# First tile's later queries passed through DRAM, and the second group's stages started at pick 16 instead of pick 50

**Trace summary.** One profiled execution on the slowest core, in us unless ns is written; L12 is line 12 of the kernel. 1 busy time (PEld: TensorE's weight loads), 2 busy tenths in 40 slices (PEclk: granted clock), 3 DMA queues, 4 the chain that ended last, 5 costly groups with the idle time before them and its releaser, 6 DMA issues.

```text
span 3574.4 us, 32133 instructions
## 1 busy us (share of the span) xinstructions
PE 3041.4 (85%) x8978; PEld 1555.5 (44%) x8978; DVE 2637.2 (74%) x6158; ACT 827.2 (23%) x2063; POOL 2275.3 (64%) x1942
## 2 busy tenths in 40 slices
PE   7897698899987898887997985458899898889887
PEld 4665344566654443333443421135544344544332
DVE  2218878786678888877998898877766778775566
ACT  2112232422122322142221211124420014430000
POOL 0006643676557667887877667776677666677775
PEclk9898897767999999998998988779999999989998
DMA  6359987999989999999999999999999999999999
GB/s 156 101 163 367 376 289 224 336 365 372 378 326 384 365 392 358 368 355 360 380 388 407 407 363 364 353 391 338 343 392 409 409 409 410 357 374 391 409 409 377
DMA packets 426294, 1261.58 MB, mean 353 GB/s; under 512 B 61063, under 2 KB 106791, under 8 KB 426106
## 3 DMA queue, kind: packets, MB, share of 16 engines
q0 software_dynamic: 276480, 1006.76, 73.6%
q1 hardware_dynamic: 141701, 247.01, 20.1%
q10 hardware_dynamic: 7936, 5.77, 0.5%
HBM read 1230.09 MB, written 29.29 MB: 352 GB/s over the span
## 4 chain that ended last, share of the span: by engine, by line
PE 44%; DMA 17%; POOL 13%; DVE 11%; issue 9%; ACT 2%; another core or an unknown queue 2%; SPq 1%; ACTq 0%; POOLq 0%; DVEq 0%
PE pY L1724 12%; DMA vbuf<-in_peer_v_dram,idx 9%; PE pb L1592 8%; POOL ubuf L980 7%; POOL vbuf L992 6%; PE pb L1346 5%; PE pb L1697 4%; DVE ubuf L2408 4%; PE pb L1610 4%; DMA ubuf<-in_peer_u_dram,idx 3%; PE pb L1681 2%; DMA R<-in_w_in_dram 2%; PE pb L1638 2%; DVE acc L2429 1%
## 5 line engine op out<-in xcount | busy, mean ns | idle before, releaser
L980 POOL DMA_INDIRECT ubuf<-in_peer_u_dram,idx x1088 | 1288.1, 1184 | 867.7 <-issue 298.1
L2408 DVE CUSTOM_DVE_ANT_0 ubuf<-ubuf,hnf 128x1024 f32<-128x1024 f32 x946 | 1141.3, 1221 | 283.1 <-DMA ubuf<-in_peer_u_dram,idx 262.4
L992 POOL DMA_INDIRECT vbuf<-in_peer_v_dram,idx x832 | 984.0, 1183 | 420.0 <-issue 215.6
L1724 PE MATMUL pY<-vbuf,dg 128*128 128x512 f32 (+1 forms) x1952 | 1019.9, 655 | 226.9 <-DMA vbuf<-in_peer_v_dram,idx 172.2
L1724 PEld LDWEIGHTS pY<-vbuf,dg 128*128 128x128 f32 (+1 forms) x1952 | 362.7, 199 | 695.5 <-issue 429.5
L2429 DVE SCALAR_TENSOR_TENSOR acc<-vbuf,gw,acc 128x1024 f32<-128x1024 f32 x344 | 441.8, 1284 | 73.6 <-DMA vbuf<-in_peer_v_dram,idx 64.6
L1697 PE MATMUL pb<-R 128*128 128x512 f32 x1024 | 457.1, 596 | 5.7 <-ACT R L1977 5.3
L1592 PE MATMUL pb<-R 128*128 128x256 f32 (+2 forms) x1152 | 364.7, 478 | 13.9 <-DMA R<-in_w_in_dram 9.6
L1697 PEld LDWEIGHTS pb<-R 128*128 128x128 f32 x1024 | 196.2, 192 | 252.5 <-issue 251.2
L1592 PEld LDWEIGHTS pb<-R 128*128 128x128 f32 x1152 | 223.6, 195 | 153.4 <-issue 96.3
L1638 PE MATMUL pb<-R 128*128 128x256 f32 (+2 forms) x768 | 250.0, 482 | 9.6 <-DMA R<-in_w_query_dram 8.9
(11 more groups left out here) (260 smaller groups left out, 2689.9 us busy)
## 6 DMA issues: line engine op xcount, KB each, us to landing
R<-in_peer_v_dram SPq DMA_DIRECT2D x128, 512.0 KB
R<-in_w_in_dram SPq DMA_DIRECT2D x12, 2048.0 KB
R<-in_w_in_dram SPq DMA_DIRECT2D x24, 1024.0 KB
R<-in_w_query_dram SPq DMA_DIRECT2D x24, 1024.0 KB
ubuf<-in_peer_u_dram,idx POOLq DMA_INDIRECT x1088
vbuf<-in_peer_v_dram,idx POOLq DMA_INDIRECT x832
R<-in_w_out_dram SPq DMA_DIRECT2D x12, 1024.0 KB
R<-in_x_prompt_dram SPq DMA_DIRECT2D x16, 512.0 KB, 9.7
```

Of the source, the lines that this page charges most:

```text
L980: pool.indirect_dma_start(out=ubuf[:, n % RING, :], out_offset=None, in_=peer_u[0], in_offset=bass.IndirectOffsetOnAxis(ap=idx[:, t % NI, ...
L992: pool.indirect_dma_start(out=vbuf[:, v % RING, :], out_offset=None, in_=peer_v[0], in_offset=bass.IndirectOffsetOnAxis(ap=idx[:, t % NI, ...
L1724: ins = pe.matmul(pY[0:rows, half, :], dg[:, CPE[m] % RDG, 0:rows], vbuf[:, v % RING, half * 512:(half + 1) * 512], start=first, stop=(t ! ...
L2408: dve.tensor_tensor_reduce(ubuf[:, n % RING, :], ubuf[:, n % RING, :], hn, 1.0, 0.0, ALU.mult, ALU.add, dots[:, q % 2, n % GRP:n % GRP + 1 ...
```

**Starting point.**

- time, median of 3 runs: 3577.88 us (3560.91 to 3583.18)
- profiled execution, its time and span: 3576.21 us, 3574.4 us
- TensorE (PE) matmuls busy: 3041.4 us, 85%
- VectorE (DVE) busy: 2637.2 us, 74%
- GpSimd (POOL) busy: 2275.3 us, 64%
- ScalarE (ACT) busy: 827.2 us, 23%
- DMA, mean over the span: 353 GB/s, 1261.58 MB

**Task.**

```python
def merge_and_ffn(x, pool_out, attn_out, gate_a, gate_b, ...):
    mixed = sigmoid(gate_a) * (pool_out @ w_branch_pool) + sigmoid(gate_b) * (attn_out @ w_branch_attn)
    h = x + mixed @ w_out
    hn = rmsnorm(h, norm_ffn_g)
    return h + peer_ffn(hn, ...)

def peer_chunk(xc, w_query, sub_keys, peer_u, peer_v):       # xc: 128 rows of 1024
    q = (xc @ w_query).reshape(C, 8, 2, 128)                 # 8 heads, two halves
    s = einsum('chpd,hpnd->chpn', q, sub_keys)               # scores against 128 keys each
    s1, i1 = top_k(s[:, :, 0], 16); s2, i2 = top_k(s[:, :, 1], 16)
    top_s, pos = top_k(all sums s1 + s2, 16)                 # 16 experts per head: 128 picks per row
    idx = expert numbers of pos; g = softmax(top_s)
    a = gelu(einsum('cd,chkd->chk', xc, peer_u[idx]))
    return einsum('chk,chkd->cd', g * a, peer_v[idx])
```

**Change tried.** For group 0, heads 1 to 7 of tile 0 are no longer scored from `qTp`: they are stored to DRAM with tile 1's (head 0 still goes directly), and loaded and scored by a schedule of their own, `choose_rest`, spread over picks 0 to 54; heads 2 to 7 are finished in pairs. The copy of a later product then waits for the stores alone. The remaining query products of group 0 are spread over picks 0 to 16 and the second group's stages over picks 16 to 280. Tile 1's choice moves from picks 52..108 to 60..140. The third group and the rate at which `peer_v` rows are taken are not touched.

```diff
-            for k, stage in enumerate(CHOICE):
+            for k, stage in enumerate(CHOICE if g or not hh else ()):
                 for x in stage:
                     put(at + npc + 1 + k + w * (k > 0), x, tiles[0], hh, *((1,) if x in ("fin_a", "fin_b") else ()))
...
+    def choose_rest():
+
+        t = FIRST[0]
+        slots = [[("q_load", (t, 1))], [(x, (t, 1)) for x in CHOICE[0]], [("top_a", (t, 1)), ("q_load", (t, 2))],
+                 [("top_b", (t, 1))] + [(x, (t, 2)) for x in CHOICE[0]],
+                 [("fin_a", (t, 1, 1)), ("gexp", (t, 1)), ("q_load", (t, 3))], [("fin_b", (t, 1, 1))]]
+        for e in range(2, PH):
+            slots.append([("top_a", (t, e))])
+            if e % 2 and e + 1 < PH:
+                slots[-1].append(("q_load", (t, e + 1)))
+            slots.append([("top_b", (t, e))])
+            if e + 1 < PH:
+                slots[-1] += [(x, (t, e + 1)) for x in CHOICE[0]]
+            if e % 2:
+                if e + 2 < PH:
+                    slots[-1].append(("q_load", (t, e + 2)))
+                slots.append([("fin_a", (t, e - 1, 2)), ("gexp", (t, e - 1)), ("gexp", (t, e))])
+                slots.append([("fin_b", (t, e - 1, 2))])
+        return slots
...
-    GROUP_AT = [(0, 50), (50, 280), (281, 600)]
-    CHOOSE_AT = {1: (52, 108), 3: (282, 364), 4: (416, 492), 6: (602, 690), 7: (718, 836), 8: (840, 940)}
+    GROUP_AT = [(0, 16), (16, 280), (281, 600)]
+    CHOOSE_AT = {0: (0, 54), 1: (60, 140), 3: (282, 364), 4: (416, 492), 6: (602, 690), 7: (718, 836), 8: (840, 940)}
...
     for t in CHOOSE_AT:
-        spread(choose(t), *CHOOSE_AT[t])
+        spread(choose(t) if t != FIRST[0] else choose_rest(), *CHOOSE_AT[t])
...
+    def stored_tiles(g, e):
+
+        return GROUPS[g] if g == 0 and e else GROUPS[g][1:]
...
                 def q_rows(g, e):
-                    for i in GROUPS[g][1:]:
+                    for i in stored_tiles(g, e):
...
                 def s_mm(t, e):
-                    if t == FIRST[g]:
+                    if (t, e) not in LN:
...
                 def q_cp(g, e):
                     if e >= 2:
-                        act.wait_ge(s_d, SN[FIRST[g], e - 2] + 1)
+                        if (FIRST[g], e - 2) not in LN:
+                            act.wait_ge(s_d, SN[FIRST[g], e - 2] + 1)
                         act.wait_ge(q_st[e % 2], 16 * QST[g, e - 2])
...
                 def q_load(t, e):
-                    for par in range(2):
-                        act.wait_ge(q_st[par], 16 * QST[TG[t], PH - 2 + par])
+                    if t == FIRST[0]:
+                        act.wait_ge(q_st[e % 2], 16 * QST[0, e])
+                    else:
+                        for par in range(2):
+                            act.wait_ge(q_st[par], 16 * QST[TG[t], PH - 2 + par])
```

More of the change, by code:

```diff
@@ L587, in build @@
     assert [args for args in SN if args in LN] == list(LN)
-    QST = {(g, e): sum(PH // 2 * (NTL[f] - 1) for f in range(g)) + (e // 2 + 1) * (NTL[g] - 1)
+    def stored_tiles(g, e):
+        return GROUPS[g] if g == 0 and e else GROUPS[g][1:]
+    QST = {(g, e): sum(len(stored_tiles(f, k)) for f in range(g + 1) for k in range(e % 2, PH if f < g else e + 1, 2))
            for g in range(GN) for e in range(PH)}
```

**Estimate beforehand.** Limits alternate: DMA full in the first fifty picks, then TensorE in the second group's projections. 26 us off slow picks, less some 5 us of new traffic and query waits, net about 22 us: 3556 us, range 3522 to 3590.

**Effect.** Change in run time: +0.69%.

| | before | after |
|---|---|---|
| median of 21 runs each | 3579.05 us (3560.91 to 3595.53) | 3603.25 us (3583.51 to 3618.10) |
| ratio, 95% interval | | 1.0069 (1.0049 to 1.0089), about 25 us |
| profiled execution, span | 3574.4 us | 3598.0 us |
| PE, DVE, POOL, ACT busy | 3041.4, 2637.2, 2275.3, 827.2 us | 3051.4, 2632.5, 2270.3, 813.3 us |
| moved by DMA | 1261.58 MB | 1263.42 MB |

A forecast was written before the change was run, and what follows sets the result against it.

The forecast's parts named there:

- a shift of traffic: First picks: the earlier weight loads take DMA time these picks must share, but were counted as no new traffic.
- strongest way to slower: Seven reloaded heads stop PE and ACT 8 us each, 56 us against 26 gained, ending near 3608 us; slower by over 1%: 0.15.
- forecast gain: Second group spread over 264 picks, not 230: 26 us from the slow picks, bound near 35 us; net about 22 us.
- the slow picks: The 44 picks after the first 52, 177 us in all: from 4.0 to about 3.4 us each.
- the fast picks 16 to 50: Among the first 52 picks, 2.5 us each with DMA full: their TensorE holes were to take second-group work.
- two chosen 40 us stretches: Profile windows in the first fifty picks, PE busy 21.6 to 23.1 of 40 us: holes of 17 + 18 us.
- the products would nearly fit there: Picks 0 to 16: remaining query products, some 40 us of PE, about what sixteen picks take at 2.5 us.

**Why the prediction was wrong.**

**Main cause of the loss.** The change starts the second group's stages at the very pick at which the first group's last query product is done. The second group's loads can't be issued before that product, as their weights take the place of the query weights, so 4 MB of weights, a row of ones and the input rows meet the stages that want the input rows. The 64 sample rows, queued behind the weights, landed 20.7 us after their issue; ScalarE waited 9.3 and 19.1 us for input rows, and with it, in program order, VectorE and the gathers: eight picks took 48.1 us, where the kernel before took 17.5 us for the same picks. With only the order of these loads turned round, the start left where it was, those eight picks took 31.3 us and the time fell from 1.0069 to 1.0013 of the kernel before; on one chip, and with four places for the products in both, the turned order took 3590.62 us against 3602.63. With the second group started at pick 32, which gives the loads 16 picks, the time was 1.0015 and the eight picks took 16.3 us. So, as measured, 12 us (the pair on one chip, with an interval of 4 to 20) to 20 us (the difference of the two ratios, from two sets of runs, and no surer) of the 25 are this order of loads.

**What the prediction did not charge: the lead of the loads.** It counted the earlier weight loads as a shift of traffic, and they did add no bytes. But in the kernel before the weights were issued 33 us ahead of the pick at which the group starts; the change cut that to nothing. The prediction's strongest way to slower was another wait, eight microseconds for each reloaded query. That did not come about as a sum: the four runs that carried the reloads but had the loads in time, or the old start, came to 0.9995, 1.0013, 1.0015 and 1.0040 of the kernel before, not to the 1.008 and more that this way would have cost.

**Where the forecast gain went.** The other step that failed is the size of the gain: the slow picks were to fall from 4.0 to about 3.4 us, 26 us in all, because the second group is spread over 264 picks in place of 230. Less than half of it is there once the loads have time. With the second group's start moved from pick 50 to 32 and nothing else, the changed kernel went from 3608.20 to 3596.89 us, 11 us (4 to 19 by the spread of the runs), and picks 16 to 280 from 814.3 to 801.3 us. With the start at pick 16 and the input rows first they took 804.2 us, against 815.7 before. The rest of the change takes this back: with the old start it costs 14 us (1.0040). So even with the input rows loaded first and four places for the products in place of two the time was only level with before (0.9995, interval 0.9966 to 1.0023). The slow stretch itself hardly got quicker; it moved. The first third of the second group's plan, of before and then of after (from pick 24 on):

```profile
413.80:694.20 280.40, 236.16 (x713) 116.70 (x714) 211.95 (x590) 86.30 (x198) 131.26 (x114) 0.86 0.84 285
```

```profile
388.10:675.70 287.60, 249.27 (x757) 122.42 (x755) 207.99 (x606) 84.42 (x201) 139.54 (x120) 0.89 0.83 282
```

It takes 280 us with 78 picks and 285 GB/s before, 288 us with 82 picks and 282 GB/s after, 3.6 and 3.5 us a pick: the gathers are held back nearly as much as ever. The prediction took the fast picks 16 to 50 as a place with holes in it and did not charge them for the work moved there. They took 81.3 us before, and the row of that stretch says what they were:

```profile
332.50:413.80 81.30, 65.84 (x191) 36.77 (x190) 73.94 (x253) 24.08 (x51) 64.02 (x56) 0.86 1.00 374
```

The DMA is full, at 374 GB/s, and TensorE idle for 15.5 us in all, not the 35 that two chosen 40 us stretches, one of them mostly ahead of pick 16 and one running past pick 50, had suggested. After the change the same 34 picks took 141.0 us, and still 123.3 with the loads turned round: 18 of the 60 us more are the order of the loads, the other 42 are the slow stretch under other picks. What was lost came back later: picks 64 to 280 took 625.7 us against 685.7, as they now had less of the second group among them. With the loads turned round, picks 16 to 64 lost 47 us and picks 64 to 280 gave back 59. So here, where TensorE and the DMA take turns as the limit, the moved work was paid where it arrived and returned where it left, with some 11 us to the good. From these pairs the loss adds up to 15 to 23 of the 25 us: 14 for the rest of the change, 12 to 20 for the order of the loads, less the 11 of gain; each of the three is unsure by some 8 us.

**Picks 0 to 16.** That the products would nearly fit there was right: 48.9 us against 41.8. In both kernels the DMA was full there, at 409 and 410 GB/s, and moved 20.0 MB against 17.2. Of the 2.8 MB more, 1.2 are query weights, stores and reloads, which at 409 GB/s are 3 of the 7 us; the other 1.6 MB are gathers, one more of each kind started ahead of pick 16, and why these picks waited for them is not shown. ScalarE's wait of 15.3 us for query stores was not the reason by itself: with four places for the products it was 6.9 us, and pick 16 still started at 340.7 us.

**What stays open.** With the second group left at pick 50 and the rest of the change kept, the time was 1.0040 (1.0014 to 1.0067), though its trace was only 5.9 us behind at pick 280; no run tells what the rest is. Behind pick 280 the dot products took 2405.5 us in the trace of before and 2414.9 to 2438.6 in those of the change and of all its variants, with the same plan there; part of that is chips and single runs, and whether a cost of the change is in it was not tried. Nor is it shown which engine's hand-over sets the rate in the second group's attention, where, from 540 to 660 us before, TensorE was busy 30.5 to 33.5 us of 40 and the DMA moved 217 to 284 GB/s.

**What to carry to other kernels.**

When a stage is moved ahead, move its loads ahead by as much, or look at what lets them be issued: here the place of the earlier weights, freed by the last product, left them no lead at all. Within one queue, put the small load that is wanted first ahead of the large ones that are wanted later: here that took ScalarE's wait for it from 19.1 us to none. And before counting holes as a gain, look at the limit of the whole stretch that is to take the work, pick by pick, and not at the emptiest windows beside it: 15.5 us of TensorE were free there, not 35.

**What the runs showed of the hardware.**

A small load waits for what its queue has taken on. The 256 KB of sample rows landed after 20.7 us when issued 11 us behind the issue of the second of two loads of 2 MB, and were in use 7.4 us after their issue when put ahead of them (issued at 352.55, ScalarE's square at 359.95 us). With the second group started at pick 32 they were issued 33 us behind the weights and were in use after 6.8 us. The Trainium skill, "DMA: Bandwidth & Descriptors", section "Queues, rings and completion order", says that SyncE's transfers share one row of rings and that on each of the 16 DMA engines descriptors are consumed in ring order; the two figures agree with that.

Issuing can wait as well. The row of ones is 8 KB; its issue held SyncE for 0.36 us in the first group, behind one weight load and before any gather ran, and for 10.79 us and 11.74 us in the second and third, behind the weight loads and with the gathers running:

```profile
37.78 0.36 SPq L1075 DMA_DIRECT2D R<-ones_scratch  x1
...
349.58 10.79 SPq L1075 DMA_DIRECT2D R<-ones_scratch  x1
...
1150.13 11.74 SPq L1075 DMA_DIRECT2D R<-ones_scratch  x1
```

So a tiny transfer in a busy queue also delays every issue behind it. In the run with the input rows first it was 9.92 us, again right behind the weights. The gathers are not needed for such a wait: at the start of the program, 279 us ahead of the first gather, the issue of the second 2 MB block, 2 us behind that of the first and with one load between them, held SyncE for 15.3 us:

```profile
4.38 15.32 SPq L1067 DMA_DIRECT2D R<-in_w_in_dram  x1
```

How much the gathers add where they do run was not tried by itself.
